# Moving the fourth head's keys, the second pair of heads' scores and the row factors inside the schedule of a gated linear attention

### What is the reference?

```python
proj = h @ w_in                       # z, q, k, v, r
logit = einsum('bsir,ire->bsie', z, w_gate_up) + b_gate
logg = log_sigmoid(logit) / GATE_TAU
b = cumsum(logg, axis=3)
qe, ke = q * exp(b), k * exp(-b)
a = where(mask, einsum('bhncd,bhnjd->bhncj', qe, ke), 0.0)
o = einsum('bhncj,bhnjv->bhncv', a, v) + qe @ state
...
o = rmsnorm(o_f + o_b, out_g) * silu(r)
y = o @ w_o
```

### Which lines change?

In the list, `r_cols` moves from behind `keys 0` to right behind the first `logits`; `mix 0` moves from behind projection chunk 7 to behind chunk 8, right before `mix 1`; `keys 3` moves from before chunk 8's step to right before chunk 9's. No operation is added or removed.

```diff
-            s += [("gla_in", 0), ("gla_in", 1), ("gla", 2), ("gla_in", 2), ("logits", 0), ("gla", 3), ("gate", 0),
+            s += [("gla_in", 0), ("gla_in", 1), ("gla", 2), ("gla_in", 2), ("logits", 0), ("r_cols", 5), ("gla", 3), ("gate", 0),
                   ("gla_in", 3), ("gla", 4), ("gate", 1), ("gla_in", 4), ("logits", 1), ("gla", 5),
-                  ("keys", 0), ("r_cols", 5), ("gate", 2), ("gla_in", 5)]
-            s += [("gla", 6), ("keys", 1), ("gate", 3), ("gla_in", 6), ("gla", 7), ("keys", 2), ("mix", 0),
-                  ("gla_in", 7), ("keys", 3), ("gla", 8), ("mix", 1), ("gla_in", 8), ("gla", 9), ("gla_in", 9), ("mixed", 0),
+                  ("keys", 0), ("gate", 2), ("gla_in", 5)]
+            s += [("gla", 6), ("keys", 1), ("gate", 3), ("gla_in", 6), ("gla", 7), ("keys", 2),
+                  ("gla_in", 7), ("gla", 8), ("mix", 0), ("mix", 1), ("gla_in", 8), ("keys", 3), ("gla", 9), ("gla_in", 9), ("mixed", 0),
```

### What did one profiled run look like?

The page is one execution under the profiler, slowest core; times in us unless marked ns, Lnnn a source line. Parts: engine busy times, 40 slices in busy tenths (PEclk is TensorE's granted clock), DMA queues, the critical chain, the costliest instruction groups (busy, mean ns, idle before and its releaser), DMA issues.

```text
span 916.8 us, 17480 instructions
## 1 busy us (share of the span) xinstructions
PE 896.1 (98%) x7233; PEld 837.5 (91%) x7233; DVE 620.3 (68%) x988; ACT 495.7 (54%) x736; POOL 0.2 (0%) x4
## 2 busy tenths in 40 slices
PE   6999999999999999999999999999999999999997
PEld 3888787999999999889999999999999999998896
DVE  3786666777767776997755555566977755555554
ACT  4449655755555567875643333356657654433333
POOL 0000000000000000000000000000000000000000
PEclk9999999999999999999999999999999999999999
DMA  9997869565564488334655555456353555555541
GB/s 326 362 325 253 279 222 361 193 233 175 183 225 164 172 195 168 92 93 139 205 189 184 184 185 184 146 185 194 126 169 124 169 184 184 184 185 184 184 138 46
DMA packets 133883, 176.34 MB, mean 192 GB/s; under 512 B 20864, under 2 KB 113452, under 8 KB 133804
## 3 DMA queue, kind: packets, MB, share of 16 engines
q1 hardware_dynamic: 132844, 173.05, 58.1%
q10 hardware_dynamic: 960, 2.16, 0.7%
HBM read 174.16 MB, written 1.05 MB: 191 GB/s over the span
## 4 chain that ended last, share of the span: by engine, by line
PE 79%; DVE 6%; DMA 6%; ACT 5%; issue 2%; SPq 2%; ACTq 0%; DVEq 0%
PE psum L1715 23%; PE psum L1707 20%; PE psum L1708 19%; PE psum L1711 4%; PE psum L1712 4%; DVE w_lo L1034 2%; DMA raw<-in_w_in_dram 2%; ACT w_hi L588 2%; DMA arena<-in_w_ada_dram 2%; DMA raw<-in_w_up_dram 1%; PE psum L2234 1%; PE psum L2255 1%; PE psum L1808 1%; PE psum L2244 1%; PE psum L2305 1%
## 5 line engine op out<-in xcount | busy, mean ns | idle before, releaser
L588 ACT ACTIVATE w_hi<-raw 128x2048 fp32r<-128x2048 f32 x135 | 256.9, 1905 | 133.9 <-PE psum L1715 115.5
L1707 PE MATMUL psum<-h_hi,w_hi 128*128 128x256 f32 x1352 | 327.8, 282 | 1.0 <-issue 0.6
L1708 PE MATMUL psum<-h_lo,w_hi 128*128 128x256 f32 x1352 | 324.1, 279 | 0.0
L1034 DVE TENSOR_TENSOR w_lo<-raw,w_hi 128x2048 fp32r<-128x2048 f32 x135 | 304.1, 2278 | 21.0 <-ACT w_hi L588 21.0
L1707 PEld LDWEIGHTS psum<-h_hi,w_hi 128*128 128x128 f32 x1352 | 254.1, 188 | 7.8 <-issue 5.2
L1708 PEld LDWEIGHTS psum<-h_lo,w_hi 128*128 128x128 f32 x1352 | 254.2, 188 | 0.8
L1715 PE MATMUL psum<-h_hi,w_lo 128*128 128x256 f32 x1352 | 186.0, 280 | 1.0 <-DVE w_lo L1034 0.8
L1715 PEld LDWEIGHTS psum<-h_hi,w_lo 128*128 128x128 f32 x1352 | 169.8, 188 | 1.7 <-DVE w_lo L1034 1.6
L1431 DVE SCALAR_TENSOR_TENSOR arena<-psum,rstd 128x256 f32<-128x256 f32 x64 | 26.8, 423 | 132.2 <-PE psum L1715 130.3
L1707 PE MATMUL psum<-a_hi,w_hi 128*128 128x256 f32 x464 | 110.7, 281 | 0.7 <-DVE a_lo L1418 0.5
L1708 PE MATMUL psum<-a_lo,w_hi 128*128 128x256 f32 x464 | 110.2, 278 | 0.0
(11 more groups left out here) (277 smaller groups left out, 912.2 us busy)
## 6 DMA issues: line engine op xcount, KB each, us to landing
raw<-in_mlp_w_in_dram SPq DMA_DIRECT2D x32, 1024.0 KB, 5.6
raw<-in_mlp_w_out_dram SPq DMA_DIRECT2D x32, 1024.0 KB, 7.2
raw<-in_w_up_dram SPq DMA_DIRECT2D x22, 1024.0 KB, 5.1
raw<-in_w_ada_dram SPq DMA_DIRECT2D x20, 1024.0 KB, 7.1
raw<-in_gla_w_in_dram SPq DMA_DIRECT2D x12, 1024.0 KB, 5.4
raw<-in_w_down_dram SPq DMA_DIRECT2D x11, 1024.0 KB, 5.4
raw<-in_w_in_dram SPq DMA_DIRECT2D x6, 1024.0 KB, 9.0
arena<-in_w_ada_dram SPq DMA_DIRECT2D x4, 1024.0 KB, 12.6
```

The source lines that it names most:

```text
L588: act.activation(chunk(w_hi, m % SPLIT_SLOTS, SPLITS[m]), chunk_raw(r % RAW_SLOTS, SPLITS[m]), ACT.Copy).then_inc(*mark("w_hi", m))
L1034: dve.tensor_tensor(chunk(w_lo, m % SPLIT_SLOTS, key), chunk_raw(r % RAW_SLOTS, key), chunk(w_hi, m % SPLIT_SLOTS, key).bitcast(F32), ALU. ...
L1707: pe.matmul(dst, high, both[0], start=start, stop=False, skip_group_check=True)
L1708: return pe.matmul(dst, high, both[1], start=False, stop=False, skip_group_check=True)
```

### What were the times without the change?

| | before |
| --- | --- |
| median of 3 runs | 919.78 us (918.37 to 920.63) |
| the profiled execution | 918.61 us |
| its span | 916.8 us |
| PE busy | 896.1 us (98%) |
| DVE busy | 620.3 us (68%) |
| ACT busy | 495.7 us (54%) |
| chain that ended last | PE 79%, DVE 6%, DMA 6%, ACT 5% |
| granted TensorE clock, mean | 0.999 |

### Did it help?

New time over old: 1.0017, so close to no change.

The change made the kernel slower, by 0.17%: the median of 20 runs is 920.61 us (918.75 to 922.76) against 918.92 us (918.13 to 920.63) of 20 runs of the kernel before, ratio 1.0017 with a 95% interval of 1.0011 to 1.0023. That is 1.6 us (1.0 to 2.1). The profiled execution has a span of 918.7 us, 1.9 us more than before. The scores that the change moves are those of the first head, which now stand next to the second head's, and not those of a second pair of heads, as the title has it.

The account below looks back on a forecast made before the run. TensorE was taken to bound the kernel where the change acts. Row factors (0.1 to 0.3 us) and scores (0.1 to 0.2 us) should give back 0.2 to 0.5 us, 0.04%: 919.4 us, range 917.6 to 921.2 us.

Parts of the forecast that it names:

- TensorE bounds the stage; what the waits show is what can be lost: Between 600 and 705 us TensorE idles only 0.8 us behind a low half and 0.4 us behind the norm's operands.
- Moving the scores costs nothing, they are 5 us ahead of their reader: Paired scores of two heads come some 3 us later, still about 5 us ahead of their product with v.
- The strongest way to a slower kernel: a bank's or ScalarE's margin too thin, 923 us: Bank's or ScalarE copies' margin stalls TensorE 3 us in that stage: about 923 us; slower by over 0.3% had chance 0.04.
- Joining the row factors to the logits gives back 0.1 to 0.3 us: Row-factor matmuls, run next to the first logits, save 0.1 to 0.3 us of edges in TensorE's stream.
- Joining the two heads' scores gives back 0.1 to 0.2 us: First head's scores, run next to the second head's, save 0.1 to 0.2 us of edges in TensorE's stream.
- The fourth head's keys move off the path, no effect: On VectorE these keys, about 2.5 us, fall behind chunk 9's low half; chunk 10's comes later with some 7 us to spare.

### Why was the prediction wrong?

The prediction was 919.4 us, within 0.3% of before (0.92), range 917.6 to 921.2 us. The change is within 0.3%, but it goes the other way: the forecast was 0.04% under the 919.78 us then known, and the kernel got slower, by a ratio of 1.0017 (1.0011 to 1.0023). That the median of 920.61 us lies inside the range is luck. The range was built around the median of three runs, 0.86 us above that of the twenty; as a ratio it ended at 1.0015.

The main cause: the scores of the first head (1.26 us of small matmuls) stood between projection chunks 7 and 8, where they filled TensorE's time until VectorE had the low half of chunk 8, the part of each 1 MB chunk of weights that VectorE makes by subtraction. Moved behind chunk 8 they no longer do. TensorE then idled 2.19 us for that low half, and in the profiled execution its granted clock behind this wait was 0.52 for 3.5 us, which cost 1.5 us more. With the scores alone put back, the stage from the first logits to the first product with v took 46.1 us instead of 48.9 (46.8 before the change), and the kernel 917.86 us, ratio 0.9996 (0.9987 to 1.0004).

Step by step:

- *TensorE bounds the stage; what the waits show is what can be lost.* This step failed. It took the absence of a wait in the kernel before for slack. The low half of chunk 8 was done at 664.26 us and its first matmul started at 664.31 us, 0.05 us later and 0.35 us behind the matmul before it, where 0.12 us is usual: TensorE was already held by VectorE, with no slack, and the list of waits did not print it. TensorE was busy 51.16 and VectorE 46.75 of the 52 us from 625 to 677 us; that VectorE set the pace at chunk 8 only its own end times show.
- *Moving the scores costs nothing, they are 5 us ahead of their reader.* The prediction asked when the scores are needed, and not what stood to follow them. Their reader did not wait, in any run; after the change the first head's masked scores were there 4.9 us later (the prediction had 3) and still 5.7 us ahead of it (672.49 and 678.15 us). The cost came from the chunk that moved forward into their place.
- *The strongest way to a slower kernel: a bank's or ScalarE's margin too thin, 923 us.* The kind was near (a thin margin that stalls TensorE), but it was VectorE's margin, which this step does not name, and the clock's part was not in it. No TensorE wait on a PSUM bank or on ScalarE stands in that stage.
- *Joining the row factors to the logits gives back 0.1 to 0.3 us.* The edges were worth more: 0.47 us of TensorE's stream (30.06 us instead of 30.53 from the first logits to chunk 7's second low-half run). None of it reached the end. VectorE, which takes its steps in the same order, stood idle 0.97 us for the row factors at 630.7 us and, some of that idle time made up on the way, began the low half of chunk 8 0.3 us later, counted from the first logits. With this move alone the stage took 47.1 us, 0.3 us more than before.
- *Joining the two heads' scores gives back 0.1 to 0.2 us.* It gave nothing: apart they took 1.26 and 1.25 us, each up to the next projection matmul, together 2.60 us (669.86 to 672.46).
- *The fourth head's keys move off the path, no effect.* A missed gain. Chunk 9's wait of 0.77 us in the kernel before was on the low half that stood behind these keys on VectorE. With keys and row factors moved and the scores left in place, the stage took 46.1 us; with the row factors alone 47.1. So the keys' move is worth 1.0 us by one profiled execution of each; the timed ratios, 0.9996 (0.9987 to 1.0004) and 1.0005 (0.9996 to 1.0014), do not separate the two.

The sum by the stage, each from one profiled execution: 46.8 us before; 47.1 with the row factors moved (+0.3); 46.1 with the keys moved too (-1.0); 48.9 with the scores moved too (+2.8). In the last step 1.5 us is the clock: with the wait filled by 17 more matmuls the stage took 47.4 us. The other 1.3 us is as long as the scores, which now have to run after the wait instead of in it. The moves do not add up one by one: the scores moved alone gave a wait of 1.51 us, no slow clock, and a stage only 0.3 us longer, since TensorE, coming later to chunk 9, no longer waited there.

The clock was the part that the prediction left out. Between 600 and 705 us of these traces a wait of 0.77 us (kernel before), 0.84 us and 1.51 us (scores alone moved) was followed by full speed, 2.4 GHz, and the one of 2.19 us by 1.2 GHz. The Trainium skill, page "TensorE: Matmul & The Clock Gate", section "What's actually happening", says that a gate passes the full or half the clock by how busy TensorE has been recently; the trace agrees, with 0.52 behind the idle stretch and 1.00 when matmuls filled it. The transfers that kept the DMA engines 0.95 busy in the same window are not the reason for the slow matmuls: in the kernel before they were 0.96 busy from 665.5 to 669.0 us, at clock 1.00.

But a wait of this length is not followed by the lower clock each time. Near the start of the program TensorE waits about 2 us for weights in every trace. First the kernel before, then the changed kernel with the scores put back:

```profile
18.60 1.07 PE L1826 MATMUL psum<-raw,c_rep 128*32 128x256 f32 x16 [2.17 <-DMA raw<-in_w_ada_dram]
18.23 1.93 PE L1826 MATMUL psum<-raw,c_rep 128*32 128x256 f32 x16 [1.88 <-DMA raw<-in_w_ada_dram]
```

The granted clock from 19 to 21 us is 1.00 in the one, behind the longer wait, and 0.50 in the other. So the 1.5 us are what the fall cost where it happened, and not a fixed price of the gap; that filling the gap prevents the fall rests on one execution as well.

What stays open: how often the clock falls behind the wait in timed runs. It does not fall in all of them: 3.5 us at 0.52 would take the mean of a whole execution down to 0.998, and two of the changed kernel's 20 runs have a mean of 1.000. They took 920.36 and 920.45 us, near the median of 920.61 us, so how much of the timed 1.6 us is the clock is not shown. The timed difference between the changed kernel and the one with the filled wait (ratios 1.0017 and 1.0011) is not separated by their intervals either; only the traces show the 1.5 us. That the scores' move is the cause of the timed loss does not hang on this: with them put back, the interval of the ratio (0.9987 to 1.0004) lies clear of that of the changed kernel (1.0011 to 1.0023).

### What carries over to other kernels?

Before moving small work away from between two large pieces, look at when the following piece's last input is ready, not only whether a wait is printed: a start within 0.1 us of its producer's end (0.05 us here) can be a wait in hiding, and the small work may be what hides it. Where one list orders several engines, read a move on each of them; the gain of 0.47 us on TensorE was lost because VectorE waited 0.97 us and came 0.3 us late to the low half. An idle gap can cost more than its length: the 2.2 us here were followed, in the profiled execution, by a slow clock that cost 1.5 us.

### What did the runs show of the hardware that was not expected?

Behind a single idle stretch of 2.2 us in a stream that is otherwise full the granted clock fell from 1.00 to 0.52, about 1 us after the work had resumed (0.97 in 664.4 to 665.5 us, 0.52 in the 3.5 us behind). Whether it falls varies from one execution to the next: near 18.5 us it stayed at 1.00 behind a wait of 2.17 us in one trace and was 0.50 behind one of 1.88 us in another. The four row-factor matmuls, each with one column of output per step, cost about 0.47 us less next to other small matmuls than alone between projection chunks, while two heads' scores next to each other took 2.60 us, no less than apart (1.26 and 1.25 us).
